# Three half-whole up pieces in a narrow block instead of six, a seventh buffer for high parts, and other leads of the splits

### Which function is being tuned?

```python
def expert_block(args):
    xb, e = args
    return (jax.nn.silu(xb @ wg[e]) * (xb @ wu[e])) @ wd[e]
```

### Which lines change?

Five edits:

- `SPLITS` 6 to 7: one more buffer for high parts. ScalarE may cast piece q once piece q - 7 is used. GpSimd's descriptor scratch goes from 8192 to 2048 to make room.
- `WHOLE` keeps only the last up piece of each group: 7, 15 and 27. Pieces 5, 13 and 25 are split in full.
- `AHEAD` 5 to 6, on ScalarE in all blocks and on VectorE in wide blocks.
- `LEADS` = 5, 4, 4, 3: VectorE's leads in the four groups of a narrow block.
- At the end of a narrow block VectorE makes the last low part before any piece of the next block (`early` is 0); at the end of a wide one, two pieces still stand ahead of it. ScalarE keeps `EARLY` = 2 in both.

```diff
-SPLITS = 6
+SPLITS = 7
-AHEAD = 5
+AHEAD = 6
+LEADS = (5, 4, 4, 3)
...
-WHOLE = tuple(up + i for _, up, units in GROUPS if units == 2 for i in (1, 3))
+WHOLE = tuple(up + i for _, up, units in GROUPS if units == 2 for i in (3,))
...
+                lead = LEADS[s] if narrow else AHEAD
-                expert_los(b, at, min(g + pieces + AHEAD, EP), narrow)
+                expert_los(b, at, min(g + pieces + lead, EP), narrow)
...
-                expert_los(b, at, min(up + units + AHEAD, EP), narrow)
+                expert_los(b, at, min(up + units + lead, EP), narrow)
...
-                past = min(up + pieces + (1 if narrow else 0) + AHEAD, EP)
+                past = min(up + pieces + (1 if narrow else 0) + lead, EP)
...
+            early = EARLY - 2 if narrow else EARLY
-                expert_los(later(b), 0, EARLY, follows == "narrow")
+                expert_los(later(b), 0, early, follows == "narrow")
-                expert_los(later(b), EARLY, AHEAD, follows == "narrow")
+                expert_los(later(b), early, AHEAD, follows == "narrow")
...
-    nc = bacc.Bacc("TRN2", target_bir_lowering=False, num_devices=1, dynamic_dma_scratch_size=8192)
+    nc = bacc.Bacc("TRN2", target_bir_lowering=False, num_devices=1, dynamic_dma_scratch_size=2048)
```

More of the change, by code:

```diff
@@ L1394, in expert_block @@
                 pieces = 2 * units
+                lead = LEADS[s] if narrow else AHEAD
                 if first and s == 2:
                     seat_all()
-                expert_los(b, at, min(g + pieces + AHEAD, EP), narrow)
-                at = min(g + pieces + AHEAD, EP)
+                expert_los(b, at, min(g + pieces + lead, EP), narrow)
+                at = min(g + pieces + lead, EP)
                 if s:
@@ L1411, in expert_block @@
                         make_pick(later(b), follows == "narrow")
-                expert_los(b, at, min(up + units + AHEAD, EP), narrow)
-                at = min(up + units + AHEAD, EP)
+                expert_los(b, at, min(up + units + lead, EP), narrow)
+                at = min(up + units + lead, EP)
                 if s:
```

### What does the profiler show before the change?

How to read it: one execution, slowest core, us unless ns; L and a number is a source line. 1 busy time by engine, 2 the same in 40 slices (tenths; PEclk the granted TensorE clock), 3 DMA queues, 4 the chain that set the end, 5 groups by cost and what they waited for, 6 DMA issues and landing times.

```text
span 1292.2 us, 16364 instructions
## 1 busy us (share of the span) xinstructions
PE 1247.1 (97%) x6366; PEld 1021.3 (79%) x6370; DVE 1089.1 (84%) x979; ACT 881.0 (68%) x777; POOL 53.7 (4%) x54
## 2 busy tenths in 40 slices
PE   7999999999999999998999999899999989999995
PEld 6989999987887887676888767688876778887764
DVE  6786555577859999999998999998899999889995
ACT  5354444454457678897777889777788977778883
POOL 0000000000000000011000002100000210000000
PEclk9999999999999999998999999899999989999997
DMA  9757666553079999999999999999999999999991
GB/s 328 259 168 244 196 196 193 191 189 128 1 279 409 403 385 384 410 401 409 409 402 377 367 409 401 409 409 401 379 365 409 402 409 409 398 371 371 409 357 52
DMA packets 146197, 422.87 MB, mean 327 GB/s; under 512 B 8768, under 2 KB 41024, under 8 KB 146112
## 3 DMA queue, kind: packets, MB, share of 16 engines
q1 hardware_dynamic: 144032, 415.83, 85.2%
q0 software_dynamic: 1072, 3.67, 0.8%
q10 hardware_dynamic: 1008, 2.24, 0.5%
HBM read 419.61 MB, written 2.10 MB: 326 GB/s over the span
## 4 chain that ended last, share of the span: by engine, by line
PE 75%; DVE 19%; issue 3%; ACT 2%; DMA 1%; DVEq 0%; ACTq 0%
PE bank L1513 55%; DVE low L1131 13%; PE bank L1891 11%; PE bank L1904 2%; PE bank L1962 2%; ACT w_hi L703 1%; DVE e_a L1431 1%; DVE low L917 1%; PE bank L1558 1%; PE bank L1741 1%; PE bank L1918 1%; PE bank L1968 1%; PE bank L1969 0%; DMA ring<-in_od_exp_wg 0%; DVE h L1387 0%
## 5 line engine op out<-in xcount | busy, mean ns | idle before, releaser
L1131 DVE TENSOR_TENSOR low<-ring,w_hi 128x2048 fp32r<-128x2048 f32 x336 | 730.1, 2211 | 67.1 <-ACT w_hi L703 66.9
L703 ACT CAST w_hi<-ring 128x2048 fp32r<-128x2048 f32 x336 | 613.1, 1850 | 115.9 <-PE bank L1513 92.9
L1513 PE MATMUL bank<-w_hi,gT_hi 128*128 128x512 f32 x448 | 177.8, 397 | 0.9 <-DVE gT_lo L1369 0.9
L1513 PE MATMUL bank<-low,gT_hi 128*128 128x512 f32 x448 | 176.7, 394 | 0.0
L1513 PE MATMUL bank<-w_hi,gT_lo 128*128 128x512 f32 x448 | 176.1, 393 | 0.0
L1891 PE MATMUL bank<-w_hi,gT_hi 128*128 128x512 f32 x400 | 161.2, 403 | 0.0
L1891 PE MATMUL bank<-low,gT_hi 128*128 128x512 f32 x400 | 160.7, 402 | 0.0
L917 DVE TENSOR_TENSOR low<-ring,w_hi 128x2048 fp32r<-128x2048 f32 x55 | 124.7, 2286 | 15.7 <-ACT w_hi L601 15.5
L1513 PE MATMUL bank<-xT_hi,w_hi 128*128 128x256 f32 x448 | 124.1, 277 | 0.0
L1513 PE MATMUL bank<-xT_lo,w_hi 128*128 128x256 f32 x448 | 123.7, 276 | 0.0
L1513 PE MATMUL bank<-xT_hi,low 128*128 128x256 f32 x448 | 123.7, 276 | 0.0
(11 more groups left out here) (286 smaller groups left out, 1740.8 us busy)
## 6 DMA issues: line engine op xcount, KB each, us to landing
ring<-in_od_exp_wg SPq DMA_DIRECT2D x112, 1024.0 KB, 9.9
ring<-in_od_exp_wu SPq DMA_DIRECT2D x112, 1024.0 KB, 11.2
ring<-in_od_exp_wd SPq DMA_DIRECT2D x112, 1024.0 KB, 10.5
ring<-in_ev_ffn_wg SPq DMA_DIRECT2D x11, 1024.0 KB, 5.4
ring<-in_ev_ffn_wu SPq DMA_DIRECT2D x11, 1024.0 KB, 5.4
ring<-in_ev_ffn_wd SPq DMA_DIRECT2D x11, 1024.0 KB, 4.9
ring<-in_ev_w_in SPq DMA_DIRECT2D x9, 1024.0 KB, 11.9
ring<-in_od_w_qkv SPq DMA_DIRECT2D x5, 1024.0 KB, 5.1
```

Of the source, the lines that this page charges most:

```text
L703: nc.scalar.copy(w_hi[:, (FRONT + q) % SPLITS, c], ring[q % RING][:, c]).then_inc(hi_ready, 1)
L1131: nc.vector.tensor_tensor(low[q % RING][:, c], ring[q % RING][:, c], w_hi[:, (FRONT + q) % SPLITS, c].bitcast(F32), ALU.subtract).then_inc ...
L1513: ins = mm(dst, fixed, moving, start=start and i == 0, stop=stop and i == 2)
```

### How long did it take before?

| | us |
|---|---|
| median of 3 runs | 1294.91 (1294.16 to 1295.12) |
| the profiled execution, its own time | 1294.06 |
| its span | 1292.2 |
| around the span | 1.9 |
| PE busy | 1247.1 (97%) |
| DVE busy | 1089.1 (84%) |
| ACT busy | 881.0 (68%) |
| a narrow block, for instance 954.0 to 1056.1 | 102.1 |
| a wide block, for instance 1056.1 to 1179.2 | 123.1 |

### What did the forecast say?

TensorE was taken to bound wide blocks, VectorE nearly filling narrow ones. Block 0, three pairs and block 7 summed 2.2 - 3 x 3.0 - 3.3 = -10.1 us from 1294.06, to 1284.0; with 0.85 for the median 1284.8, range 1278 to 1297.

### What happened to the run time?

New time over old: 0.9925, so faster.

The changed kernel takes 1285.61 us (median of 4 runs, 1285.26 to 1286.42), the kernel before beside it on the same chip 1295.01 (1294.16 to 1297.66). The ratio is 0.9925, with a 95% interval from 0.9908 to 0.9942. Forecast were 1284.8 us. The profiled execution took 1285.56, its span is 1283.8 (before 1292.2).

What follows compares the result with a forecast made beforehand.

Steps and rivals of the forecast that it cites:

- Order at the end: End of a narrow block: its last low part no longer waits behind the next block's pieces 0 and 1, -4.4 us.
- S: Moment VectorE starts a narrow block's last low part, 1051.68 in block 5 before; forecast 1045.8, 5.9 us earlier.
- A seventh buffer: Narrow block: one more buffer and the shorter end wait remove all 4.8 us of VectorE's gaps before ScalarE's casts.
- More to split: Narrow block: pieces 5, 13, 25 in full add 3.3 us of VectorE work and save TensorE 2.8 us.
- What is late next: Wide block: twelve pieces before the first addition to h make TensorE wait 2.9 us; each pair still gains 3.0 us.
- Wide block 0: Block 0's spreading already waits for the addition (0.46 us); lead 6 puts one more piece ahead, +2.2 us.
- The rival of falling clocks: New waits lower the clock in four wide blocks, 3.5 us each, giving 1298.8; only inside narrow blocks, 1293; chance 0.15.
- Block 7: Last narrow block, with none following: gaps gone and more VectorE work, TensorE reaches pieces 40 and 41 3.3 us earlier.
- Loads and gather: Loads stay hidden in a 222 us pair; a gather wait of about 1 us disappears in the new 2.9 us wait.
- the slower side: VectorE's gaps in narrow blocks stay, coming from the in-order engine chain rather than buffer count: +8.6, 1303.5 us; chance 0.10.
- scratch rival: Smaller descriptor scratch doubles the 11.6 us gathers, rows for blocks 2, 4, 6 land 11 us late: 1313 us; chance 0.05.
- the better case of 1276: Wide-block wait smaller because VectorE gets further ahead: up to 2.9 us more per pair, -8.7, at 1276; chance 0.08.

Runs made afterwards that it cites:

- six-buffer kernel: The changed kernel with the seventh buffer and the lead of 6 undone together (six buffers, lead 5), the other edits kept: 1275.74 us, ratio 0.9852.

### Why the prediction came out as it did, step by step

**The forecast time held,** 0.8 us from the median, but not each term did, and some misses cancelled: the profiled execution itself is 1.6 us above its sum (1285.56 against 1284.0), and the 0.85 us that I added for the median did not come again.

- **Order at the end:** right. It brings S 4.39 us within the change (4.4 forecast); in time it is worth 5.5 us alone and 7 within the change. The wait at the transpose measured 2.48 us where I put 2.5. The leads 5, 4, 4, 3, which I had only in this step and gave no term, are worth 8.6 us alone, the most of the four.
- **"A seventh buffer": the step that failed.** I read VectorE's six gaps as a shortage of buffers, since each ended with a ScalarE cast, and credited the buffer with 4.8 us at S. In the change it is worth 0.35 (91.05 without it, 90.70 with it). The gaps have more than one cure: in block 5 the buffer alone leaves 1.7 us of the 4.8, the fewer half-whole pieces alone 2.7, the leads alone 0.4, and the three edits without the buffer none. I gave the whole effect to one edit and did not ask what the others would have left for it. The size came true, the cause did not. For the buffer alone the forecast would have been wrong: S came 3.1 us earlier and nothing was gained. Why the leads close the gaps was not measured by itself. A likely reading is that VectorE no longer has to fill nearly all buffers before it may serve the activation for which TensorE waits, so that TensorE gives buffers back sooner.
- **S:** 90.70 us after the block's start instead of 97.68, thus 7.0 us earlier; forecast 5.9. Of the 1.1 between them 0.35 is that VectorE's unbroken run starts earlier, 4.98 us before the block instead of 4.63. Of its length, 95.68 us instead of 102.31, the gaps are 4.8 and the two pieces 4.4, which leaves 2.55 us for the three fuller pieces where I put 3.3.
- **More to split:** alone it cost 3.0 us, in the full kernel nothing that can be measured. It moves S by 0.68 and 0.67 us and not by its 3.3 of work, since with more half-whole pieces VectorE idles instead.
- **What is late next:** right in place and size. 29.26 us to the addition (29.3), a wait of 3.18 us in block 6 (2.9) and 2.65 in block 0 (2.7). The run with lead 5 in wide blocks took this away. I had counted it as the change's price without asking which part of the change it belongs to; it belongs to the lead that the buffer brought, and without it the change is 10 us better.
- **Wide block 0:** under-sized. Up to block 1 it is +5.0 us, not +2.2. The longer wait is 2.65 - 0.46 = 2.2 as forecast; the clock behind it costs 1.7; the rest, about 1.2, lies before this wait. That is within what the front does by itself: with six half-whole pieces, whose program is the same up to here, the spreading comes at 404.53 instead of 406.49.
- **The clock: missed in half of its places.** I forecast none in blocks 1, 3 and 5 and none behind the new waits. It fell in blocks 1 and 3, for 3.4 us each (in block 5 of before it was 7 us), and not in 5; and it fell with two of the four new waits (blocks 0 and 4). The rival of falling clocks was right in kind for those, at 1.7 us each and not 3.5. The Trainium skill ("TensorE: Matmul & The Clock Gate", section "HAM oscillation — how this bites in real kernels") tells of a kernel whose waits of about 3 to 5 us for loads between bursts of matmuls each bring TensorE back to half rate. Here it is less regular: waits of 2.40 to 2.65 us came with a fall in blocks 0, 1, 3 and 4, and the longest, 3.18 us in block 6, kept 1.00.
- **Block 7:** -3.9 us against -3.3. S stands 90.11 us behind the start of the block instead of 93.33.
- **Loads and gather:** no loss on TensorE. My sign for "wrong", ScalarE waiting for loads inside a narrow block, did appear (in block 5 four waits, 2.5 us together), yet VectorE found every high part of block 5 ready. The sign was badly chosen: it should have been VectorE's idle time.
- **The rivals:** No gap is left in block 5, so the slower side fell. Its reason, that the gaps come from the order of the three engines and not from the number of buffers, was still half right: order alone closes all but 0.4 us. The sum of the scratch rival is off: 2.2 + 3 x 7 - 3.3 = 19.9 makes it 1314.8, not 1313. The smaller scratch changes nothing (1274.75 and 1275.74), and the better case of 1276 exists, but needs the lead of a wide block at 5.

### What carries over to other kernels?

When an engine idles for its supplier in an in-order chain, look at how far its own program makes it run ahead, and not only at the number of buffers: of 4.8 us of gaps, all of them ending with a cast, a buffer alone left 1.7 and the order alone 0.4, and with the order the buffer had nothing left to do. A deeper queue is not free if its depth is also the lead of the engine that fills it, since the small operation that others wait for stands behind each further piece (2.20 us here, four times). And cost each edit's share separately, of a gain and of a new wait: the forecast of the sum was good, and still the change was better without one of its parts. Two traces can be compared block by block only where the granted clock is set beside them: one fall is 1.7 us, and it came and went where the instructions were the same.

### What did the runs show of the hardware that was not expected?

- **The clock after a wait is not set by the length of the wait alone.** In the kernel after, the waits of blocks 2, 5 and 6 (2.41, 2.48 and 3.18 us) left it at 1.00; block 0's (2.65) came with a stretch at half, as did these two, of blocks 1 and 4:

```profile
588.18 1.09 PE L1965 MATMUL bank<-ident,e_a 128*128 128x128 f32 x4 [2.47 <-DVE eT_hi L1378]
```

```profile
851.35 0.76 PE L1971 MATMUL bank<-ey_hi,pickT 128*128 128x512 f32 x1 [2.40 <-DVE h L1388]
```

What decides between them stays open.
- **A gather on GpSimd that starts beside VectorE's run of low parts ends with it.** GpSimd's timeline of the kernel before, of the kernel after, and of the one with a last lead of 2:

```profile
1025.87 11.56 POOL L583 DMA_INDIRECT xn<-token_rows,row_of  x1 [107.16 <-DVE row_of L1435]
```

```profile
1023.31 9.35 POOL L584 DMA_INDIRECT xn<-token_rows,row_of  x1 [105.29 <-DVE row_of L1437]
```

```profile
1017.30 7.16 POOL L584 DMA_INDIRECT xn<-token_rows,row_of  x1 [105.64 <-DVE row_of L1437]
```

Before, five low parts run to 1036.60 and the gather ends at 1037.43; after, four run to 1031.84 and it ends at 1032.66; with a last lead of 2, three run to 1023.64 and it ends at 1024.46. It is 0.8 us behind each time, and again in the six-buffer kernel (1024.45 and 1025.27). The gathers that the narrow blocks wait for took 2.70 us in both kernels. I had taken the 11.6 us as the instruction's own length and feared a collision; it follows VectorE's order instead, and with the new order it ended 4.8 us sooner. The leads do this: changed alone they bring it from 11.56 to 9.36 us, while the buffer, the half-whole pieces and the order at the end leave it at 11.6.
